# Convolution stage: other chunks on TensorE and VectorE, tap stacks on GpSimd, sums of squares on all rows

## The edit

TensorE takes the taps of chunks 1, 3, 4, 5, 6 and VectorE those of 0, 2, 7 (before: 1, 3, 5, 6, 7 and 0, 2, 4). The tap stacks are built by GpSimd, with four buffers instead of three for the stacks and the shifted copies. On TensorE only the tap products of chunk 1 stay within the gated unit's loop; the others come behind it. VectorE does nine taps per step of the loop and none of a chunk that is not gated yet. ScalarE issues the copies of chunks 5 and 6 ahead of its part of the weight split instead of behind it. The sums of squares are made with a matrix of ones, so that all 128 rows hold all 256 of them; root and reciprocal are taken on that, in place of per-token columns spread by diagonals and two more products.

```diff
--- before.py
+++ after.py
@@ -29,7 +29,7 @@
 NEG = -1e30
 BANK = 512
 CHUNK = 2048
-ARENA = 15424
+ARENA = 16288
 ATT_ARENA = 13680
 RAWS, PARTS = 6, 3
 MOE_CHUNKS = 96
@@ -299,15 +299,15 @@
 
 
 
-PE_CONV = (1, 3, 5, 6, 7)
-DVE_CONV = (0, 2, 4)
+PE_CONV = (1, 3, 4, 5, 6)
+DVE_CONV = (0, 2, 7)
 GLU_BANKS, SIGS = 4, 4
 NROWS = TAPS + 7
-STEP_TAPS = 8
+STEP_TAPS = 9
 SHIFTS, GROUP = 4, 32
 JUMPS = (TAPS + 1) // SHIFTS
 ZLEN = SEQ + SHIFTS * (JUMPS - 1)
-PACKS = 3
+PACKS = 4
 
 
 def conv_bank(i):
@@ -327,7 +327,8 @@
     WZ = M.at(10400, SHIFTS, KC, JUMPS)
     EYE4 = M.at(10656, GROUP)
     Z = M.at(10688, PACKS, SHIFTS, ZLEN)
-    PACKED = [M.hn[:, 0, :], M.hn[:, 1, :], M.at(14096, 1024)]
+    PACKED = [M.hn[:, 0, :], M.hn[:, 1, :], ROWS, M.at(15232, 1024)]
+    EPSC = M.at(16256, 1)
     BIAS, CNORM, ANORM, FNORM = TAPS, TAPS + 1, TAPS + 2, TAPS + 3
     NC = MOE0
     s_x = [sem(f"x_in{c}") for c in range(TC)]
@@ -342,11 +343,10 @@
     s_conv, s_pack, s_cmm, s_cev = (sem(x) for x in ("conv_chunk_dve", "packed", "conv_chunk_pe", "conv_evac"))
     s_wz, s_wze, s_clear = sem("tap_columns"), sem("tap_columns_out"), sem("shift_clear")
     s_shift = [sem(f"shifted{i}") for i in range(PACKS)]
-    s_ms, s_sd, s_rs, s_z, s_y = (sem(f"conv_{k}") for k in ("ms", "sd", "rs", "z", "y"))
-    s_dg, s_bc = sem("conv_rstd_diag"), sem("conv_rstd_rows")
+    s_sd, s_rs, s_z, s_y = (sem(f"conv_{k}") for k in ("sd", "rs", "z", "y"))
     s_out, s_res = sem("conv_out"), sem("conv_res")
 
-    SQ_ORDER = (1, 3, 0, 2, 5, 6, 4, 7)
+    SQ_ORDER = (1, 0, 2, 3, 4, 5, 7, 6)
 
     def copies(eng, c, shifts):
         i = PE_CONV.index(c) % PACKS
@@ -402,6 +402,8 @@
             pool.wait_ge(s_pool, 3)
             g.memset(U[:, :, 0:TAPS - 1], 0.0).then_inc(s_const, 1)
             pool.wait_ge(s_const, 1)
+            g.memset(EPSC, EPS).then_inc(s_const, 1)
+            pool.wait_ge(s_const, 2)
             pack_chain = Link(pool, s_clear)
             pack_chain(g.memset(WZ, 0.0))
             for x in range(SHIFTS):
@@ -429,6 +431,24 @@
                                       compare_op=ALU.is_ge, fill=NEG, base=end, channel_multiplier=1))
                 chain(g.affine_select(out=M.cvalid[:, c:c + 1], in_=M.cvalid[:, c:c + 1], pattern=[[0, 1]],
                                       compare_op=ALU.is_ge, fill=0.0, base=end, channel_multiplier=1))
+
+            def build(c):
+                i = PE_CONV.index(c)
+                if i == 0:
+                    pool.wait_ge(s_wze, 2)
+                    pool.wait_ge(s_clear, 1 + SHIFTS)
+                if i < 2:
+                    pool.wait_ge(s_tp, 4)
+                if i == 2:
+                    pool.wait_ge(s_colsT, 1)
+                if i >= PACKS:
+                    pool.wait_ge(s_cmm, i - PACKS + 1)
+                shape = [P, SHIFTS, JUMPS, GROUP]
+                g.tensor_tensor(pack(i), WZ[:, :, c].unsqueeze(3).to_broadcast(shape),
+                                EYE4.unsqueeze(1).unsqueeze(1).to_broadcast(shape), ALU.mult).then_inc(s_pack, 1)
+
+            for c in PE_CONV:
+                build(c)
 
         @block.scalar
         def _(act):
@@ -504,23 +524,24 @@
                     a.copy(WZ[0:last], w[0:last]).then_inc(s_wze, 1)
                     a.copy(WZ[last:P, :, :, 0:JUMPS - 1], w[last:P, :, :, 0:JUMPS - 1]).then_inc(s_wze, 1)
                     a.copy(M.cols2[:], M.ps[:, 6, SEQ:SEQ + 38]).then_inc(s_cols, 1)
+                if c + PARTS >= KC and c in PE_CONV:
+                    shift(c)
                 st.split_hi(act, c + PARTS)
-                if c in PE_CONV:
+                if c + PARTS < KC and c in PE_CONV:
                     shift(c)
-                if c == 4:
+                if c == 5:
                     square(1)
-                if c == 6:
-                    square(3)
                     square(0)
             act.wait_ge(s_small, 64)
             a.copy(M.wg[0][:], WG).then_inc(s_smallh, 1)
-            for c in SQ_ORDER[3:-2]:
+            for c in SQ_ORDER[2:-2]:
                 square(c)
             load_sqrt_table(nc, M)
             for c in SQ_ORDER[-2:]:
                 square(c)
-            act.wait_ge(s_ms, 1)
-            a.activation(M.stat[:, 4:6], M.stat[:, 2:4], ACT.Sqrt).then_inc(s_sd, 1)
+            act.wait_ge(s_const, 2)
+            act.wait_ge(s_ssum, 1)
+            a.activation(RSTD[:, 1], M.ps[:, 6, 0:SEQ], ACT.Sqrt, scale=1.0 / D, bias=EPSC).then_inc(s_sd, 1)
             for p in range(KC // 2):
                 cs = slice(2 * p, 2 * p + 2)
                 act.wait_ge(s_z, 2 * p + 2)
@@ -579,42 +600,25 @@
                         ins = v.tensor_tensor(ACC[:, c], ACC[:, c], RSTD[:, 0], ALU.add)
                         ins.then_inc(s_conv, 1)
 
-            def build(c):
-                i = PE_CONV.index(c)
-                if i == 0:
-                    dve.wait_ge(s_wze, 2)
-                    dve.wait_ge(s_clear, 1 + SHIFTS)
-                if i < 2:
-                    dve.wait_ge(s_tp, 4)
-                if i >= PACKS:
-                    dve.wait_ge(s_cmm, i - PACKS + 1)
-                shape = [P, SHIFTS, JUMPS, GROUP]
-                v.tensor_tensor(pack(i), WZ[:, :, c].unsqueeze(3).to_broadcast(shape),
-                                EYE4.unsqueeze(1).unsqueeze(1).to_broadcast(shape), ALU.mult).then_inc(s_pack, 1)
+            def ready(c, count):
+                return min(count, TAPS * sum(x <= c for x in DVE_CONV) - done[0])
 
             for c in range(KC):
                 glu(c)
-                if c in PE_CONV:
-                    build(c)
-                taps(STEP_TAPS // 2)
+                taps(ready(c, STEP_TAPS // 2))
                 st.split_lo(dve, c + PARTS)
-                taps(STEP_TAPS - STEP_TAPS // 2)
+                taps(ready(c, STEP_TAPS - STEP_TAPS // 2))
             taps(len(todo))
             dve.wait_ge(s_smallh, 1)
             v.tensor_tensor(M.wg[1][:], WG, M.wg[0][:], ALU.subtract).then_inc(s_smalll, 1)
-            dve.wait_ge(s_ssum, 1)
-            v.tensor_scalar(M.stat[:, 2:4], M.ps[:, 6:8, 0], 1.0 / D, EPS, ALU.mult, ALU.add).then_inc(s_ms, 1)
+            dve.wait_ge(s_cev, len(PE_CONV))
             dve.wait_ge(s_sd, 1)
-            v.reciprocal(M.stat[:, 6:8], M.stat[:, 4:6]).then_inc(s_rs, 1)
+            v.reciprocal(RSTD[:, 1], RSTD[:, 1]).then_inc(s_rs, 1)
             dve.wait_ge(s_rs, 1)
-            for t in range(TC):
-                v.tensor_scalar(SIG[:, t, 0:P], M.ident[:], M.stat[:, 6 + t:7 + t], None, ALU.mult).then_inc(s_dg, 1)
-            dve.wait_ge(s_cev, len(PE_CONV))
-            dve.wait_ge(s_bc, 1)
 
             def z(p):
                 for c in (2 * p, 2 * p + 1):
-                    v.scalar_tensor_tensor(SQ[:, c], ACC[:, c], COLS[:, c, CNORM:CNORM + 1], M.ps[:, 5, 0:SEQ], ALU.mult,
+                    v.scalar_tensor_tensor(SQ[:, c], ACC[:, c], COLS[:, c, CNORM:CNORM + 1], RSTD[:, 1], ALU.mult,
                                            ALU.mult).then_inc(s_z, 1)
 
             def y_lo(p):
@@ -696,10 +700,7 @@
                 pe.wait_ge(s_sq, n + 1)
                 if n == 0:
                     pe.wait_ge(s_cols, 2)
-                for t in range(TC):
-                    mm = pe.matmul(M.ps[:, 6 + t, 0:1], SQ[:, SQ_ORDER[n], t * P:(t + 1) * P], M.ones[:, 0:1],
-                                   start=(n == 0), stop=(n == KC - 1))
-                return mm
+                return pe.matmul(M.ps[:, 6, 0:SEQ], M.ones[:], SQ[:, SQ_ORDER[n]], start=(n == 0), stop=(n == KC - 1))
 
             for c in range(KC):
                 glu(c)
@@ -707,24 +708,19 @@
                     tap_columns()
                 if c == 3:
                     tap_products(1)
-                if c == 5:
-                    tap_products(3)
+            tap_products(3)
+            sum_squares(0)
+            sum_squares(1)
+            tap_products(4)
+            sum_squares(2)
             tap_products(5)
-            for n in range(3):
-                sum_squares(n)
-            tap_products(6)
             sum_squares(3)
             sum_squares(4)
-            tap_products(7)
+            tap_products(6)
             for n in range(5, KC):
                 mm = sum_squares(n)
             mm.then_inc(s_ssum, 1)
-            keep_clock(pe, M, 4, 24)
-            pe.wait_ge(s_dg, TC)
-            for t in range(TC):
-                mm = pe.matmul(M.ps[:, 5, t * P:(t + 1) * P], M.ones[:], SIG[:, t, 0:P], start=True, stop=True)
-            mm.then_inc(s_bc, 1)
-            keep_clock(pe, M, 4, 40)
+            keep_clock(pe, M, 4, 44)
             for p in range(KC // 2):
                 pe.wait_ge(s_yl, p + 1)
                 w = st.parts(pe, KC + p, 2)
```

## The program it belongs to

```python
def conformer_conv(h, w_in, dw, dw_bias, conv_norm, w_out):
    u = h @ w_in                        # 1024 -> 2048
    a, b = jnp.split(u, 2, axis=-1)
    u = a * jax.nn.sigmoid(b)           # the gated unit
    u = lax.conv_general_dilated(       # 31 taps, each channel by itself, causal
        u, dw[:, None, :], window_strides=(1,), padding=((CONV_WIDTH - 1, 0),),
        dimension_numbers=("NWC", "WIO", "NWC"), feature_group_count=CONV_CH) + dw_bias
    u = jax.nn.silu(rmsnorm(u, conv_norm))   # mean square over the 1024 channels
    return u @ w_out
```

## Where the time went without the edit

| | |
|---|---|
| time, median of 3 runs | 927.54 us (926.49 to 928.05) |
| time of the profiled execution; its span | 928.1 us; 926.2 us |
| mean granted TensorE clock | 0.973 |
| busy share: TensorE, VectorE, ScalarE, GpSimd | 95%, 79%, 62%, 1% |
| VectorE: last tap sum of the convolution | 104.28 us, takes 0.42 us |
| VectorE: first scaling by the norm (line 617) | starts at 110.72 us |
| VectorE idle between 60 and 110 us | 3.8 us for ScalarE's split, 1.9 us for the sigmoid, 1.9 us for the sums of squares |
| granted clock, 84 to 96 us; 96 to 103 us; 103 to 115 us | 0.72; 1.00; 0.72 |

### Its profile

The page is one execution under the profiler, slowest core; times in us unless marked ns, Lnnn a source line. Parts: engine busy times, 40 slices in busy tenths (PEclk is TensorE's granted clock), DMA queues, the critical chain, the costliest instruction groups (busy, mean ns, idle before and its releaser), DMA issues. The chain is left out here.

```text
span 926.2 us, 12289 instructions
## 1 busy us (share of the span) xinstructions
PE 880.2 (95%) x4944; PEld 738.1 (80%) x4944; DVE 733.8 (79%) x783; ACT 574.2 (62%) x551; POOL 10.8 (1%) x30
## 2 busy tenths in 40 slices
PE   5999799999999999998999899899999999999997
PEld 5987678888888888886888688678888888888885
DVE  3688757888988988985865757757888988988984
ACT  4342446777777777773735734356777777777771
POOL 3000000000000000000000000000000000000000
PEclk7998899999999999999899899999999999999999
DMA  6956131899999999995574200041999999999961
GB/s 226 314 174 206 48 135 48 294 367 380 364 374 380 360 372 372 351 396 211 172 238 181 92 2 1 28 156 46 338 366 365 383 381 374 364 379 373 363 261 48
DMA packets 110064, 238.13 MB, mean 257 GB/s; under 512 B 7530, under 2 KB 19340, under 8 KB 110002
## 3 DMA queue, kind: packets, MB, share of 16 engines
q1 hardware_dynamic: 107968, 235.64, 70.6%
q10 hardware_dynamic: 2034, 1.63, 0.7%
HBM read 232.25 MB, written 1.05 MB: 252 GB/s over the span
## 5 line engine op out<-in xcount | busy, mean ns | idle before, releaser
L214 DVE TENSOR_TENSOR lo<-raw,hi 128x2048 fp32r<-128x2048 f32 x218 | 498.9, 2290 | 93.5 <-ACT hi L208 90.3
L208 ACT CAST hi<-raw 128x2048 fp32r<-128x2048 f32 x218 | 417.2, 1914 | 171.3 <-PE ps L161 160.5
L159 PE MATMUL ps<-hi,moe_xg_hi 128*128 128x512 f32 x512 | 203.1, 397 | 1.8 <-PE ps L161 1.8
L161 PE MATMUL ps<-hi,moe_xg_lo 128*128 128x512 f32 x512 | 199.7, 390 | 0.0
L160 PE MATMUL ps<-lo,moe_xg_hi 128*128 128x512 f32 x512 | 199.5, 390 | 0.0
L159 PEld LDWEIGHTS ps<-hi,moe_xg_hi 128*128 128x128 f32 x512 | 96.1, 188 | 23.5 <-DVE moe_gu L998 4.2
L161 PEld LDWEIGHTS ps<-hi,moe_xg_lo 128*128 128x128 f32 x512 | 96.2, 188 | 20.6
L160 PEld LDWEIGHTS ps<-lo,moe_xg_hi 128*128 128x128 f32 x512 | 96.3, 188 | 18.9
L159 PE MATMUL ps<-hi,moe_gut_hi 128*128 128x512 f32 x256 | 99.6, 389 | 0.0
L160 PE MATMUL ps<-lo,moe_gut_hi 128*128 128x512 f32 x256 | 99.6, 389 | 0.0
L161 PE MATMUL ps<-hi,moe_gut_lo 128*128 128x512 f32 x256 | 99.6, 389 | 0.0
(11 more groups left out here) (318 smaller groups left out, 1065.6 us busy)
## 6 DMA issues: line engine op xcount, KB each, us to landing
raw<-in_moe_w SPq DMA_DIRECT2D x192, 1024.0 KB, 6.3
raw<-in_a_w_in SPq DMA_DIRECT2D x8, 1024.0 KB, 9.0
raw<-in_w_kv SPq DMA_DIRECT2D x6, 1024.0 KB, 7.3
raw<-in_a_w_out SPq DMA_DIRECT2D x4, 1024.0 KB, 7.0
raw<-in_b_w_in SPq DMA_DIRECT2D x4, 1024.0 KB, 5.2
raw<-in_b_w_out SPq DMA_DIRECT2D x4, 1024.0 KB, 5.3
conv_arena<-conv_arena ACTq DMA_DIRECT2D x40, 35.5 KB, 2.8
h<-in_x SPq DMA_DIRECT2D x2, 512.0 KB, 7.0
```

Of the source, the lines that this page charges most:

```text
L159: pe.matmul(out, x[0], w[0], start=start, stop=False)
L161: return pe.matmul(out, x[1], w[0], start=False, stop=stop)
L208: self.nc.scalar.copy(self.M.hi[:, n % PARTS], self.M.raw[:, n % RAWS]).then_inc(self.hi, self.counted(n))
L214: eng.tensor_tensor(self.M.lo[:, x], self.M.raw[:, n % RAWS], self.M.hi[:, x], ALU.subtract).then_inc(self.lo, self.counted(n))
```

## Timing with the edit

New time over old: 1.008, so slower.

The changed kernel takes 934.35 us (median of 4 runs, 933.73 to 935.77) against 927.06 us before (4 runs): ratio 1.008, 95% interval 1.0062 to 1.0097. It is 7.3 us slower. The profiled execution took 935.77 us, its span is 934.1 us, the mean granted clock is 0.975 (before 0.973).

A forecast was written before the change was run, and what follows sets the result against it. VectorE was taken to bound the convolution stage and TensorE the rest. Last tap sum +3.7 us and tail -1.5 us gave +2.2, plus 0.3 for colder products: 930.0 us, between 924.0 and 934.0.

The forecast's parts named there:

- this mechanism: ScalarE, chunks 5 and 6: copies issued before the split hold it 5.2 to 6.6 us; about 12 us of new VectorE waiting.
- Its way to the other side: Convolution stage: early issue costs VectorE little, 6 us of stacks and 1.5 us of tail come through; about 920.5 us; faster 0.28.
- its own terms of 6 and 1.5 us: Savings in the faster case: 6 us of tap stacks off VectorE, 1.5 us of tail before the first scaling.
- Removed: five tap stacks, about 6 us of VectorE, which GpSimd has idle time for: Convolution stage: five stacks of 1.2 us each leave VectorE, about 6 us, and fit into GpSimd's idle time.
- played the two engines' programs through: Replay of VectorE and ScalarE with earlier durations: gating 5 at 69.5 us, gating 7 at 93.3 instead of 85.6.
- the term for the last tap sum: End of VectorE's convolution work: last tap sum ends near 108.4 us instead of 104.7, +3.7 us.
- the tail: Last tap sum to first scaling: about 4.5 us instead of 6.0; 3.4 us go, a 1.8 us reciprocal comes in.
- 0.3 us for colder products: Allowance for colder products, 0.3 us added to the sum of +2.2 us.

## Review

### Why the prediction was right about the side and wrong about the size

**The main cause is the order on ScalarE.** The kernel became slower because ScalarE issues the shifted copies of chunks 5 and 6 ahead of its part of the weight split. The issue waits for VectorE's gating and then holds ScalarE 5.3 to 6.0 us; VectorE's part of the split waits for ScalarE's, and the taps behind it wait too. VectorE idled 5.78 and 6.50 us there. With this order alone put back the kernel took 925.34 us instead of 934.35; with this order alone put into the kernel before, that took 934.93 us instead of 927.43 (the kernel before was measured anew with each series: 927.06, 927.43 and 927.72 us). The prediction had this mechanism, on both chunks, with waits of about 6 us each, and that held. Its way to the other side, that the early issue costs little and the kernel takes 920.5 us (920.0 by its own terms of 6 and 1.5 us), did not come.

**The step that failed: "Removed: five tap stacks, about 6 us of VectorE, which GpSimd has idle time for".** The prediction asked whether GpSimd had time, and not what its work does to VectorE. The five stacks came off VectorE, but while GpSimd built four of them one behind the other, 32.8 to 40.9 us, a tap of VectorE took 2.01 us instead of 0.35, two taps 4.19 instead of 0.87, a split 4.00 instead of 2.29, and during the fifth four taps took 3.32 us instead of 1.66. What these rows have too much adds up to 8.35 us, more than the stacks' own 5 x 1.2 us on VectorE. With the stacks left out altogether, the last tap sum came 3.2 us earlier, counted from VectorE's first gating: the rest of the 8.35 us fell into time in which VectorE would have waited for ScalarE in any case (2.50, 0.93 and 1.4 us of such waits stand in that trace and not in the changed kernel's). In the kernel before, moving the stacks alone gave 926.92 against 927.72 us, nothing that can be measured. And with ScalarE's split late, the 6 us are worth little even where nothing holds VectorE up, because it then waits the longer for that split: with the stacks on VectorE the two waits were 4.65 and 5.38 us, with no stacks at all 5.80 and 6.59 us, and the last tap sum came only 1.3 us earlier. This part the prediction had right: it had played the two engines' programs through without the stacks, and found waits of about 6 us.

The Trainium skill, SBUF — State Buffer, section "Who interferes with whom", says that VectorE and GpSimd share a pair of SBUF ports as an exclusive lock, and that a VectorE instruction with two SBUF inputs contends with a GpSimd instruction that reads SBUF; by its section "Summary: rules for kernel authors" the second one to issue is blocked in full until the first finishes. The trace agrees for the instructions with two input tensors: two taps took 4.19 us, about two GpSimd stacks (1.97 us each), and the split 4.00 us. The tap of 2.01 us has one input tensor, beside its column of weights, and was held for about a stack as well.

**The sum.** Predicted were 930.0 us, from 924.0 to 934.0, and 934.35 was measured, outside the range. Most of the 4.35 us missing stand in the term for the last tap sum, which was put at 108.4 us and ended at 112.31, 3.9 us later. The stacks' hold on VectorE is 3.2 of these. The other 0.7 us is there without that hold: in the kernel without stacks the last gating came at 94.04 us, where the prediction, playing both engines' programs through with the durations measured before, had 93.3, and the last tap sum ended at 109.31. Half a microsecond more is the tail from there to the first scaling.

**The tail was right but for half a microsecond.** Taking the sums of squares on all rows replaced the diagonals and their products by a reciprocal of 256 columns. It was put at 1.8 us and took 1.75, and the tail from the last tap sum to the first scaling, put at 4.5 us, took 5.0 instead of 6.0 us. Where the half microsecond lies was not tried. ScalarE waits 1.42 us between the last square and the root, for TensorE's last products of the sum of squares; these took 2.08 us at a granted clock of 0.50, the lower level of 1.2 GHz, after TensorE had idled 3.77 us:

```profile
112.81 2.08 PE L703 MATMUL ps<-conv_arena,ones 128*128 128x256 f32 x4 [3.77 <-ACT conv_arena L509]
```

The prediction had allowed 0.3 us for colder products.

**The rest of the change is a gain.** With the order on ScalarE and the place of the stacks both undone, the kernel took 924.37 us against 927.43, ratio 0.9969 (0.9949 to 0.999). Its last tap sum and its tail together are 5.4 us shorter than before; only 3.1 us of it reach the end. From the first scaling to 116.0 us the granted clock was 0.86 there against 0.96 in the like stretch before. Whether that is where the rest went was not tried.

### What to carry to other kernels

Before a DMA issue is moved ahead of compute in one engine's program, ask what it waits for and how long it holds the engine, and then who waits for the instruction that it now stands in front of. Here eight issues in front of a 1.9 us cast stopped the engine that bounds the stage, twice. When work moves from VectorE to GpSimd, look at what VectorE's instructions cost while GpSimd works, and place that work where VectorE waits anyway: here 10.3 us of stacks on GpSimd lengthened VectorE's instructions by 8.35 us, and 6 us taken off the bounding engine were worth nothing. And when the outcome of a bundle is bad, test its parts by themselves: one part of this one cost 9 us and hid a gain of about 3.

### What the runs showed of the hardware

- Eight copies of 35.5 KB, all within SBUF, hold ScalarE 5.0 to 6.7 us, 0.62 us each in the median, and what stands behind them on ScalarE waits; one copy takes 2.4 us from issue to landing in the median (the changed kernel). The Trainium skill, DMA: Bandwidth & Descriptors, section "Issuing engines are not separate DMA queues", calls the issue time usually small beside the transfer. For these copies it is a quarter of the time to landing, and for eight in a row over twice that time; the measurement decides.
- While GpSimd builds four stacks one behind the other (8.04 us), VectorE gets through about one instruction per stack: a tap in 2.01 us, two taps in 4.19 us, and a split that takes 4.00 us instead of 2.29.
- A stack of 128 x 1024 takes GpSimd 1.97 us (the first two of the changed kernel; the fifth 2.24 us) and VectorE 1.21 us.
- A reciprocal of float32 on VectorE took 0.166 us for 2 columns, 0.755 us for 96 and 1.75 us for 256.
